# Causal convolution: five diagonal taps moved from TensorE to ScalarE products with accumulating transfers

## The edit

TensorE sums 10 of tile 1's taps (every third) instead of 15 (every second), one tap behind each of the units 10 to 19. The five others become ScalarE products with accumulating transfers, so that both tiles send the same 20 taps. The additional products stand behind units 12 to 16, three each instead of two. VectorE's taps in tile 0 stay as they are.

```diff
 THIRD_TAPS = [k for k in range(1, TAPS) if k % 3 == 0]
-PE_TAPS = [k for k in range(1, TAPS) if k % 2 == 0]
-SENT_TAPS = ([k for k in range(1, TAPS) if k % 3], [k for k in range(1, TAPS) if k % 2])
-PRODUCTS_AT = {5: 2, 6: 3, 7: 3, 8: 2, 9: 2, 10: 2, 11: 2, 12: 2, 13: 2, 14: 2, 15: 2, 16: 2, 17: 3, 18: 3, 19: 3}
+PE_TAPS = [k for k in range(1, TAPS) if k % 3 == 0]
+SENT_TAPS = [[k for k in range(1, TAPS) if k % 3]] * 2
+PRODUCTS_AT = {5: 2, 6: 3, 7: 3, 8: 2, 9: 2, 10: 2, 11: 2, 12: 3, 13: 3, 14: 3, 15: 3, 16: 3, 17: 3, 18: 3, 19: 3}
 THIRDS_AT = {6: 3, 7: 3, 8: 2, 9: 2}
-PE_TAPS_AT = {9: 1, 10: 1, 11: 1, 12: 1, 13: 2, 14: 2, 15: 2, 16: 2, 17: 1, 18: 1, 19: 1}
+PE_TAPS_AT = {u: 1 for u in range(10, 20)}
```

## The program it belongs to

```python
proj = h @ w_in[l]
(hq, hf, hi, hg, sq, sk, sv, iq, ik, iw, cu) = jnp.split(proj, offsets, axis=-1)
o_a = hgrn2_mixer(hq, hf, hi, hg, lower_bounds[l], hg_onorm_w[l])
o_b = dsa_mixer(sq, sk, sv, iq, ik, iw)
o_c = conv_module(cu, cv_w[l], cv_b[l], cv_ln_w[l], cv_ln_b[l])
mix = jnp.concatenate([o_a, o_b, o_c], axis=-1) @ w_out[l]

def conv_module(u, cv_w, cv_b, ln_w, ln_b):
    a, b = jnp.split(u, 2, axis=-1)
    h = a * jax.nn.sigmoid(b)
    h = lax.conv_general_dilated(                     # 31 taps, depthwise, causal
        h, cv_w[:, None, :], window_strides=(1,), padding=[(CV_WIDTH_FILTER - 1, 0)],
        dimension_numbers=('NWC', 'WIO', 'NWC'), feature_group_count=CV_WIDTH) + cv_b
    mu = jnp.mean(h, axis=-1, keepdims=True)
    var = jnp.mean(jnp.square(h - mu), axis=-1, keepdims=True)
    return jax.nn.silu((h - mu) * lax.rsqrt(var + EPS) * ln_w + ln_b)
```

## The kernel as it stood

| | before |
|---|---|
| time, median of 3 runs | 1324.13 us (1324.09 to 1324.75) |
| the profiled execution's own time | 1326.83 us |
| its span in the profile | 1325.2 us |
| TensorE, matrix products: busy | 1271.5 us (96%) |
| VectorE: busy | 851.0 us (64%) |
| ScalarE: busy | 584.9 us (44%) |
| GpSimd: busy | 100.9 us (8%) |
| chain that ended last | PE 80%, DVE 10%, ACT 4%, issue 3%, DMA 2%, POOL 1% |

### One profiled run, no edit

How to read it: one execution, slowest core, us unless ns; L and a number is a source line. 1 busy time by engine, 2 the same in 40 slices (tenths; PEclk the granted TensorE clock), 3 DMA queues, 4 the chain that set the end, 5 groups by cost and what they waited for, 6 DMA issues and landing times.

```text
span 1325.2 us, 18843 instructions
## 1 busy us (share of the span) xinstructions
PE 1271.5 (96%) x6601; PEld 1032.8 (78%) x6601; DVE 851.0 (64%) x1273; ACT 584.9 (44%) x840; POOL 100.9 (8%) x149
## 2 busy tenths in 40 slices
PE   5899999999899999999999999998999999999997
PEld 4677778788688788788888887887788887777786
DVE  5789987658665333344444787774366667887863
ACT  4466435433354211344332565332233346878742
POOL 7014210000000000000000000110011000000000
PEclk8899999989799899999999999998999999999999
DMA  8586952315536333333233223333223242333231
GB/s 316 159 231 134 196 129 80 112 48 178 156 111 179 91 95 95 88 102 92 84 98 93 94 64 96 96 95 95 80 84 90 80 119 72 88 98 88 60 95 63
DMA packets 209192, 146.57 MB, mean 111 GB/s; under 512 B 7602, under 2 KB 192097, under 8 KB 209136
## 3 DMA queue, kind: packets, MB, share of 16 engines
q1 hardware_dynamic: 200784, 134.40, 34.0%
q0 software_dynamic: 6128, 10.38, 4.3%
q10 hardware_dynamic: 2224, 1.05, 0.3%
HBM read 135.06 MB, written 2.10 MB: 104 GB/s over the span
## 4 chain that ended last, share of the span: by engine, by line
PE 80%; DVE 10%; ACT 4%; issue 3%; DMA 2%; POOL 1%; DVEq 0%; SPq 0%; ACTq 0%; POOLq 0%
PE banks L398 24%; PE banks L400 24%; PE banks L399 24%; ACT w_hi L370 2%; DMA raw<-in_ada_w 1%; DVE w_lo L382 1%; PE banks L692 1%; PE banks L1094 1%; PE banks L1095 1%; PE banks L1053 1%; POOL e L2577 1%; DVE xc L2375 1%; DVE vh L2274 1%; PE banks L714 0%; DVE prob L1943 0%
## 5 line engine op out<-in xcount | busy, mean ns | idle before, releaser
L382 DVE TENSOR_TENSOR w_lo<-raw,w_hi 128x1024 fp32r<-128x1024 f32 x204 | 250.9, 1234 | 138.3 <-ACT w_hi L370 133.1
L398 PE MATMUL banks<-h_hi,w_hi 128*128 128x512 f32 x800 | 325.3, 407 | 10.9 <-DVE h_lo L2340 3.6
L400 PE MATMUL banks<-h_hi,w_lo 128*128 128x512 f32 x800 | 315.5, 394 | 0.0
L399 PE MATMUL banks<-h_lo,w_hi 128*128 128x512 f32 x800 | 315.3, 394 | 0.0
L370 ACT ACTIVATE w_hi<-raw 128x1024 fp32r<-128x1024 f32 x204 | 213.6, 1051 | 175.5 <-PE banks L400 153.6
L398 PEld LDWEIGHTS banks<-h_hi,w_hi 128*128 128x128 f32 x800 | 152.8, 191 | 52.6 <-issue 11.5
L399 PEld LDWEIGHTS banks<-h_lo,w_hi 128*128 128x128 f32 x800 | 152.9, 191 | 34.5 <-issue 3.8
L400 PEld LDWEIGHTS banks<-h_hi,w_lo 128*128 128x128 f32 x800 | 152.4, 191 | 32.7
L398 PE MATMUL banks<-n_hi,w_hi 128*128 128x512 f32 x280 | 110.5, 395 | 3.5 <-DVE h_lo L2340 2.3
L400 PE MATMUL banks<-n_hi,w_lo 128*128 128x512 f32 x280 | 109.0, 389 | 0.0
L399 PE MATMUL banks<-n_lo,w_hi 128*128 128x512 f32 x280 | 109.0, 389 | 0.0
(11 more groups left out here) (390 smaller groups left out, 1864.3 us busy)
## 6 DMA issues: line engine op xcount, KB each, us to landing
raw<-in_mlp_w SPq DMA_DIRECT2D x64, 512.0 KB, 4.0
raw<-in_a_w_in SPq DMA_DIRECT2D x48, 512.0 KB, 3.8
raw<-in_ada_w SPq DMA_DIRECT2D x40, 512.0 KB, 4.6
raw<-in_w_in SPq DMA_DIRECT2D x28, 512.0 KB, 4.4
raw<-in_b_w_in SPq DMA_DIRECT2D x24, 512.0 KB, 3.7
raw<-in_a_w_out SPq DMA_DIRECT2D x16, 512.0 KB, 4.0
raw<-in_b_w_out SPq DMA_DIRECT2D x16, 384.0 KB, 3.4
raw<-in_w_out SPq DMA_DIRECT2D x8, 512.0 KB, 4.4
```

Of the source, the lines that this page charges most:

```text
L382: dve.tensor_tensor(dst, src, hi, ALU.subtract).then_inc(split_lo, 1)
L398: pe.matmul(dst, l_hi, r_hi, start=first, stop=False)
L399: pe.matmul(dst, l_hi, r_lo, start=False, stop=False)
L400: return pe.matmul(dst, l_lo, r_hi, start=False, stop=last)
```

## A guess before measuring

TensorE's chain, nearly balanced with VectorE from 100 to 166 us, was taken as the bound. Of 4.3 us removed, 3 us or more return as waits: 1324.1 - 0.7 = 1323.4 us, range 1320.5 to 1326.0 us.

## Timing with the edit

The edit hardly moved the run time (+0.36%).

The changed kernel took 1326.88 us, the median of 20 runs (1323.51 to 1331.53), against 1323.87 us for the kernel before, measured beside it (20 runs, 1319.41 to 1324.86). The ratio is 1.0036, with a 95% interval of 1.0027 to 1.0045: slower by about 0.36%, or 4.8 us by that ratio; the two medians lie 3.0 us apart, the means of the 20 runs 4.9 us. Two repetitions in the experiments gave 1.0030 (1.0018 to 1.0042) and 1.0042 (1.0029 to 1.0055).

A forecast was written before the change was run, and what follows sets the result against it.

The forecast's parts named there:

- no change: Whole kernel: the time stays within 0.2% of the kernel before, chance 0.63.
- ScalarE's 1.65 us of additional work: ScalarE, 100 to 166 us: loses five 0.28 us diagonals, gains five 0.61 us products; 1.65 us net, off the path.
- the strongest way to a slower kernel: Products behind units outrun transfers; a 1.4 us buffer wait recurs three times before weight splits: +4.2, 1328.3 us; slower 0.17.
- TensorE's 4.3 us: TensorE, 100 to 166 us: five taps of 0.86 us removed; 3 us or more return as waits at the levels.
- 0.47 us at 168 us: TensorE's chain at 168 us: 0.47 us counted as already waiting for VectorE, beside 1.2 us at its weight load.
- The gain of 0.7 us: Whole kernel: about 0.7 us faster, half of VectorE's 1.25 us idle time in the two windows from 100 to 166 us.
- the three units of lead: Rival: lead absorbs VectorE's lag, so the whole 4.3 us come off, 1319.8 us; chance of faster by over 0.2%: 0.20.

## Afterwards

### Why the prediction was wrong

The prediction was 1323.4 us, within 1320.5 to 1326.0, with 0.63 on no change; the change made the kernel slower, by 0.36% in the ratio of the runs (medians 1326.88 against 1323.87 us).

**The main cause: ScalarE, which works in order, waits for buffers.** A product may be written only when the transfer that reads its buffer, four products back, has landed. Transfers into one sum go one after the other; in the changed kernel those into the sum `cacc` were issued at 146.10, 149.95, 155.67, 159.41, 165.74, 170.82 and 175.10 us, 4.8 us apart on average. Two sums take turns, so about one product left every 2.4 us in this stretch. GpSimd's timeline of the changed kernel shows the line of them:

```profile
146.10 0.85 POOL L2540 DMA_DIRECT2D cacc<-rstd  x1 [3.54 <-DMA cacc<-ssq]
...
155.67 0.86 POOL L2540 DMA_DIRECT2D cacc<-rstd  x1 [3.49 <-DMA cacc<-sqb]
...
170.82 0.86 POOL L2540 DMA_DIRECT2D cacc<-sqb  x1 [3.30 <-DMA cacc<-rstd]
```

Three products a unit ask for one every 2.1 to 2.4 us (units 11 to 14 of the kernel before ended 6.3 to 7.2 us apart), and four buffers hold no reserve. From unit 15 on the units are longer (8.4 to 8.6 us apart before), but by then the transfers are behind, and ScalarE's last long wait, of 3.43 us, ends at 170 us. ScalarE's waits for transfers between 100 and 210 us rose from 2.0 to 23.7 us; the split of the weights, which stands behind the products in its list, came late, and VectorE, the engine that sets the pace of this stage, waited 2.92 us for one of them. With the five products added and TensorE's taps left as they were, the kernel took 1.0030 of the time before (1.0016 to 1.0045). With the whole change, but up to eight buffers, each of which comes round after six products or more from the 13th product on, ScalarE waited 2.1 us and the kernel took 1.0003 (0.9990 to 1.0015), on a chip where the change took 1.0042 (1.0029 to 1.0055). The same 38 transfers are in both, so it is not the transfers by themselves that cost the time.

**The step that failed** is the prediction's sentence that ScalarE's 1.65 us of additional work are off the path because it is busy for only 20.39 and 15.98 of 33 us in the two windows from 100 to 166 us. Its work did grow by little (busy 584.9 to 587.9 us over the span); what grew was the time it stood in its list. The idle share was taken as room, although each product carries a wait for another queue. This case was named as the strongest way to a slower kernel, with a chance of 0.17 for slower by over 0.2%, and priced from one wait of 1.4 us that would recur three times, 4.2 us. The mechanism was right and the waits were mis-sized: there are 15 of them, up to 4.3 us long, 23.7 us in all. That the sum came near (4.2 us against 4.8) is luck, for much of this was not lost: ahead of the splits it took the place of 12.3 us that ScalarE had waited for TensorE in the kernel before.

**That TensorE's 4.3 us would not be gained was right.** The prediction held that VectorE, busy for 64.75 of 66 us, lets TensorE come early only to make it wait at the levels. In the changed kernel TensorE waits 3.76 us at level 0 of the recurrence for VectorE's last decay step, which starts at 150.53 us, and at 150.15 us before. The prediction also counted 0.47 us at 168 us as a wait for VectorE; its row calls them issue, time without a wait that the profile shows, and nothing in the sum hangs on them. With the taps removed alone the wait is 3.75 us, and the time 1.0014 (1.0002 to 1.0026). The gain of 0.7 us was not there either. That VectorE's lag is absorbed by the three units of lead, for 1319.8 us, is out.

**TensorE's clock.** Behind the wait of 3.76 us at level 0 the granted clock was 0.72 from 150 to 156 us, part of it at 1.2 instead of 2.4 GHz. TensorE's timeline of the changed kernel shows the same product in that stretch and behind it:

```profile
153.45 0.63 PE L400 MATMUL banks<-w_hi,h_lo 128*128 128x512 f32 x1
...
156.37 0.39 PE L400 MATMUL banks<-w_hi,h_lo 128*128 128x512 f32 x1
```

The Trainium skill, TensorE: Matmul & The Clock Gate, section "What's actually happening", gives just these two levels of the clock, the lower one for an idle array. The first trace of this case agrees, but with more buffers and no long wait left TensorE stood idle for 3.74 us at the same place, and the clock from 133 to 166 us was 1.00. It is not the main cause: with the taps kept on TensorE and the products added, the clock there stayed at 1.00 and the loss was 0.30%; and with more buffers and one long wait left the times with and without the five taps were alike (1.0008 both), although the clock from 150 to 156 us was 0.53 without them and 1.00 with them. A share of up to 3.4 us for the removal alone can't be excluded (the upper end of 1.0026). Over whole executions the clock does take part: its mean was 0.976 in the 38 timed runs of the changed kernel and 0.978 in 73 of the kernel before. Among the runs at 0.977 alone the medians were 1326.57 us (9 runs) and 1324.20 us (27 runs), so that about 2.4 us of the loss are there at an equal clock; whether the rest follows from the change or is chance is not shown.

**What stays open.** Lateness here is how much later VectorE starts an instruction than in the kernel before, each counted from its last decay step at 150 us. Three traces of the changed kernel are late by 0.87, 3.89 and 0.77 us at level 3 of the recurrence, at about 181 us; the whole loss is about 4.8 us. The first and the third are traces of the fastest execution of their series (1323.51 us of 20 runs, 1323.15 us of 6), the second of one at the median (1326.50 against 1326.54 us), so that the 3.89 us may be nearer to the usual loss; one trace can't show that. The runs also spread more than before (1323.51 to 1331.53, against 1319.41 to 1324.86 us). Neither the sum of ScalarE's waits nor the lateness at level 1 sets the time by itself: with more buffers but one wait of 11.9 us left they were 16.0 and 4.66 us, and the kernel took 1.0008. What does go with the loss is the split of weights right behind the decays: it was 2.9 to 5.2 us late in the four traces with the added products and four buffers, and on time (0.00 us) in the five others, of which one lost time elsewhere, with 7.0 us of wait for a buffer at 192 us. Shown is that the loss goes when more buffers keep ScalarE from waiting ahead of that split; how the many waits cost 4.8 us is only argued.

### What to carry to other kernels

An engine's idle time is room only for work that doesn't wait: before work is given to an engine that runs in order, compare the rate at which the list will ask for a buffer with the rate at which buffers come back (here one product in 2.1 to 2.4 us against one transfer in about 2.4), and look at what stands behind the wait. Where the rate is that close, more buffers may cost nothing and take the wait away; here four more were found in tiles that lie idle in this stage. Here work taken from an engine that was fully busy gained nothing, because the engine that it meets at the next hand-over was fully busy too.

### What the runs showed of the hardware

An accumulating transfer of 256 KB, between two tiles of the core's on-chip memory, landed a median of 3.9 to 4.8 us after its issue. The view of DMA issues of the changed kernel, 100 to 200 us (KB each, median us to landing):

```profile
cacc<-sqb POOLq DMA_DIRECT2D x9, 256.0 KB, 3.9
omix<-sqb POOLq DMA_DIRECT2D x9, 256.0 KB, 4.1
cacc<-rstd POOLq DMA_DIRECT2D x5, 256.0 KB, 4.5
cacc<-ssq POOLq DMA_DIRECT2D x4, 256.0 KB, 4.8
...
```

The Trainium skill, DMA: Bandwidth & Descriptors, section "Anatomy of one DMA — SWDGE (gpsimd) path", gives 2.0 us and the bytes at 436 GB/s for a transfer issued from GpSimd, which would be an estimated 2.6 us; the accumulating ones here, beside the stream of weights, took 1.5 to 1.8 times that, and the measurement decides. The same page of the Trainium skill, section "Rules for kernel authors", has it that an accumulating transfer must wait for the earlier one into the same bytes; this kernel does so, and the waits of GpSimd for the transfer before (up to 4.2 us each in the changed kernel) are the price. The two sums moved about one product in 2.4 us, and more buffers did not make that faster: without a long wait left, the issues into `cacc` from 145.61 to 176.66 us were 5.2 us apart on average, against 4.8 us in the changed kernel. The buffers only let ScalarE go on.
